# A first norm applied to the products instead of the inputs, and six modulation loads moved into the first FFN

## The edit

The root is taken out of `h`: a tile is multiplied by the gain of its channels alone as soon as it has landed, and the product of `rec` is multiplied by the root per column when the bank is read. The shift goes into column 0 of `h`, and its product comes back as a per-channel bias of `rec`. Loads of x alternate with the chunks of the first modulation. VectorE, no longer ScalarE, reads the banks of `rec`. Of the 20 modulation items 14 stay in the mixer, two stand behind `wout`, three in the first FFN's steps 3 to 5, one in its down product; in steps 3 to 5 the gate's leftover rows are multiplied right behind the gate.

```diff
 (SP)
-            for k in range(KT):
-                sp.dma_start(h[:, k, :], a["x_slots"][:, k, :]).then_inc(x_landed[k], 16)
             for i, x in enumerate(ITEMS):
 ...
+                if x == ("rec", 0) or x[0] == "cmod" and x[1]:
+                    for t in range(2 * x[1], 2 * x[1] + 2):
+                        sp.dma_start(h[:, t, :], a["x_slots"][:, t, :]).then_inc(x_landed[t], 16)
 (order of the mixer's items, PE)
-    for what in ("mod", "mod", "rec 2", "mod", "mod", "rec 3", "mod", "mod", "gates 0", "gates 1", "mod", "rec 4",
-                 "mod", "mod", "mod", "rec 5", "mod", "gates 2", "gates 3", "mod", "rec 6", "mod", "rec 7", "mod",
-                 "gates 4", "gates 5", "mod", "mod", "mod", "gates 6", "gates 7", "mod", "branch 0", "mod", "mod"):
+    for what in ("mod", "rec 2", "rec 3", "gates 0", "gates 1", "mod", "rec 4", "mod", "mod",
+                 "mod", "rec 5", "gates 2", "gates 3", "mod", "rec 6", "mod", "mod", "rec 7",
+                 "gates 4", "gates 5", "mod", "mod", "gates 6", "mod", "mod", "gates 7", "branch",
+                 "mod", "pair 0", "mod", "pair 1"):
 (order of the items)
+    return mixer, [("wout", 0), ("wout", 1)] + BEHIND_WOUT + ffn(0) + [("pool",)] + ffn(1)
 (PE)
-            chunk_modulation(0)
-            chunk_columns(0)
-            warm_up(ident, PAUSE, bank[bank_of(("pos", 6, 0))])
+            first_channels(0)
             for q in range(1, CHUNKS):
+                k = 2 * q
                 chunk_modulation(q)
-                first_channels(2 * q - 2)
+                slot_stats(k)
                 chunk_columns(q)
-                first_channels(2 * q - 1)
-            first_channels(KT - 2)
+                first_channels(k - 1)
+                slot_stats(k + 1)
+                if q < CHUNKS - 1:
+                    first_channels(k)
             first_channels(KT - 1)
+            spread_rstd()
+            first_channels(KT - 2)
 ...
-            warm_up(ident, SHORT_PAUSE, bank[bank_of(("y", "wout", 2))])
+            modulation(*BEHIND_WOUT[0][1:])
             turn(0, range(2))
+            modulation(*BEHIND_WOUT[1][1:])
             ffn(0, "wout", 3)
 (PE, FFN step)
                     for kind in ("gate", "up"):
+                        if kind == "up" and early_left(("gate", layer, s)):
+                            left_halves([0])
 ...
+                    if (layer, s) in MOD_IN_STEP:
+                        modulation(*MOD_IN_STEP[layer, s][1:])
 (ACT)
-                        src = take(act, unit)
-                        act.activation(rec[:, c * CW:(c + 1) * CW], src[:, 0:CW], ACT.Copy).then_inc(freed[bank_of(unit)], 1)
 (DVE)
-            def norm_slots(k):
-                dve.tensor_tensor(h[:, k, :], h[:, k, :], rstd_cols[:, :], ALU.mult).then_inc(normed, 1)
+            def add_position(k):
+                dve.wait_ge(x_landed[k], 16)
 ...
+                dve.tensor_tensor(h[:, k, :], h[:, k, :], pos_all[:, k, :] if k < KS else rec[:, :], ALU.add).then_inc(summed, 1)
+            def gain(k):
+                dve.wait_ge(squared, k + 1)
+                dve.tensor_scalar(h[:, k, 1:NCOL], h[:, k, 1:NCOL], cols[:, KT + k:KT + k + 1], None, ALU.mult)
+                dve.tensor_copy(h[:, k, 0:1], cols[:, k:k + 1]).then_inc(gained, 1)
 (DVE, conv)
+                    for c in range(CT):
+                        src = take(dve, unit)
+                        if c == 0:
+                            dve.tensor_copy(bias, src[:, 0:1])
 ...
+                        ins = dve.tensor_tensor(rec[:, c0:c1], src[:, c0 - c * CW:c1 - c * CW], rstd_cols[:, c0 - FIRST_COL:c1 - FIRST_COL], ALU.mult)
+                        ins.then_inc(freed[bank_of(unit)], 1)
 ...
+                    link(dve.tensor_scalar(bounds, bounds, bias, None, ALU.add))
 (DVE, once, for the window)
-            dve.tensor_tensor(h[:, 0:KS, 0:WIN], h_hi[:, :, W0:WEND].bitcast(F32), h_lo[:, :, W0:WEND].bitcast(F32),
-                              ALU.add).then_inc(window_whole, 1)
+            link(dve.tensor_tensor(h[:, 0:KS, 0:WIN], h_hi[:, :, W0:WEND].bitcast(F32), h_lo[:, :, W0:WEND].bitcast(F32), ALU.add))
+            dve.tensor_tensor(h[:, 0:KS, 0:WIN], h[:, 0:KS, 0:WIN], of_window.to_broadcast([P, KS, WIN]), ALU.mult)
+            link(dve.tensor_tensor(h[:, KS, 0:WIN], h[:, KS, W0:WEND], rstd_cols[:, W0 - FIRST_COL:WEND - FIRST_COL], ALU.mult))
+            dve.tensor_tensor(h[:, :, 0:WIN], h[:, :, 0:WIN], by_channel, ALU.add).then_inc(window_whole, 1)
```

More of the change, by code:

```diff
@@ L45 @@
 KS, KSW = 7, 7 * LB
+SQUARES = 3
 TOK = (NCOL + 3) // 4
@@ L112, in items_in_order, with ffn @@
 def items_in_order():
-    mixer = [("rec", 0)] + [("cmod", q) for q in range(CHUNKS)]
+    mixer = [("cmod", 0), ("rec", 0)] + [("cmod", q) for q in range(1, CHUNKS)]
     for x in MIXER:
[L116 to L119, removed]
+        mixer += {"rec": [x[:2]] if x[-1] == 0 else [], "branch": [("branch", 0), ("branch", 1)], "pair": []}.get(x[0], [x])
+    def ffn(layer):
+        out = []
+        for s in range(NSTEP):
+            out += [("gate", layer, s), ("up", layer, s)] + ([MOD_IN_STEP[layer, s]] if (layer, s) in MOD_IN_STEP else [])
+        for i in range(NSTEP):
+            out += [MOD_IN_DOWN] * (layer == 0 and 4 * i == MOD_TILE) + [("down", layer, i)]
+        return out
+    return mixer, [("wout", 0), ("wout", 1)] + BEHIND_WOUT + ffn(0) + [("pool",)] + ffn(1)
 def units_in_order():
@@ L132, in units_in_order @@
         elif x[0] == "branch":
-            mixer += [("branch", i) for i in range(3)] + pair_units(0) + pair_units(1)
+            mixer += [("branch", i) for i in range(3)]
+        elif x[0] == "pair":
+            mixer += pair_units(x[1])
         elif x == ("mod", *GROUPS[0][-1], 3):
             mixer.append(("mods", 0))
-        elif x == ("mod", *GROUPS[1][-1], 3):
-            mixer.append(("mods", 1))
     def ffn(layer, stage):
@@ L148, in ffn @@
                 out += pair_units(IN_STEP[layer, s])
-        return out + [("hid", layer, NSTEP - 1, 0), ("hid", layer, NSTEP - 1, 1)]
-    chunks = [("cmod", 0), ("cols", 0)] + [(kind, q) for q in range(1, CHUNKS) for kind in ("cmod", "cols")]
-    return ([("pos", k, c) for k in range(KT) for c in range(CT)] + [("stat",)] + [("rstd", j) for j in range(4)] + chunks
+        return out + [("hid", layer, NSTEP - 1, 0), ("hid", layer, NSTEP - 1, 1)] + [("mods", 2)] * (layer == 0)
+    positions = [[("pos", k, c) for c in range(CT)] for k in range(KT)]
+    positions[5] += [("cmod", 0)]
+    positions[KT - 1] += [("cols", 0)]
+    chunks = [(kind, q) for q in range(1, CHUNKS) for kind in ("cmod", "cols")]
+    return (sum(positions, []) + chunks + [("stat",)] + [("rstd", j) for j in range(4)]
             + [("rec", 0, j, c) for j in range(2) for c in range(CT)] + mixer
-            + y("wout") + halves(0) + ffn(0, "wout")
+            + y("wout") + halves(0) + [("mods", 1)] + ffn(0, "wout")
             + y("down0") + [("post", "down0"), ("pre", "pool")] + [("pooled", i) for i in range(3)] + pair_units(4)
@@ L163, with early_left @@
 UNIT = {u: i for i, u in enumerate(UNITS)}
+def early_left(x):
+    return x[0] == "gate" and x[1] == 0 and x[2] >= 3
 def last_reads():
@@ L169, in last_reads @@
     at = {x: i for i, x in enumerate(steps)}
-    last = {"rec": lambda x: ("rec", x[1], 1), "branch": lambda x: ("branch",), "gate": lambda x: ("up",) + x[1:]}
+    last = {"rec": lambda x: ("rec", x[1], 1), "branch": lambda x: ("branch",), "gate": lambda x: ("gate" if early_left(x) else "up",) + x[1:]}
     return [at[last[x[0]](x) if x[0] in last else x] for x in ITEMS]
@@ L190, in banks @@
 def banks():
-    held, out, turn = [0] * 8, {}, 3
+    held, out, turn = [0] * 8, {}, 6
     for u in UNITS:
-        if u[0] in ("mods", "cmod", "stat") or u[0] == "pair" and u[1] > 1 and u[2] == 4:
+        if u[0] == "cmod":
+            b = 6
+        elif u[0] in ("mods", "stat") or u[0] == "pair" and u[1] > 1 and u[2] == 4:
             b = 7
+        elif u[0] == "pos":
+            b = (CT * u[1] + u[2]) % 6
         elif u[0] == "rstd":
-            b = 3 + u[1]
+            b = 7 - u[1] % 2
         elif u[0] == "cols":
@@ L226, in item_freed @@
         last = {"wout": 1, "down": NSTEP - 1}.get(x[0])
-        if last is not None and x[-1] != last or x[0] == "mod" and (x[3] < 3 or x[1:3] not in (GROUPS[0][-1], GROUPS[1][-1])):
+        if last is not None and x[-1] != last or early_left(x) or x[0] == "mod" and (x[3] < 3 or x[1:3] not in [g[-1] for g in GROUPS]):
             used += 1
@@ L315, in program @@
     emb = place("emb", [P, 2, 512], offset["lru"] + 64 + 4096, F32R)
-    squares = place("squares", [P, 4, NCOL], r_high)
-    rstd_cols = place("rstd_cols", [P, NCOL], offset["rec"])
-    token_rstd = place("token_rstd", [P, TOK], r_high + 16 * NCOL)
+    pos_all = place("pos_all", [P, KS, NCOL], r_high)
+    token_rstd = place("token_rstd", [P, TOK], offset["lru"] + 4 * 2080)
```

(165 more changed lines are left out.)

60 lines of the change are left out of this document (25 added, 35 removed).

## The program it belongs to

```python
def layer_forward(x, cond, p, h0):          # layer 0: mixer "rglru", layer 1: "pool"
    sh1, sc1, g1, sh2, sc2, g2 = modulation(cond, p['mod_w'], p['mod_b'])   # silu(cond) @ w + b
    h = rms_norm(x, p['mix_pre_g']) * (1.0 + sc1) + sh1        # rms over the 1024 channels of a token
    y, state = rglru_mixer(h, ...)
    x = x + g1 * rms_norm(y, p['mix_post_g'])
    h = rms_norm(x, p['ffn_pre_g']) * (1.0 + sc2) + sh2
    return x + g2 * rms_norm(swiglu(h, p['ffn_w_in'], p['ffn_w_out']), p['ffn_post_g']), state

def rglru_mixer(h, h0, w_in, ...):
    gate_br, rec = jnp.split(h @ w_in, 2, axis=-1)
    u = centred_depthwise_conv(rec, conv_w, conv_b)            # 4 taps along the tokens
    hf, hb = rglru_direction(u, ..., False), rglru_direction(u, ..., True)   # sigmoid gates, linear scans
    return ((hf + hb) * gelu(gate_br)) @ w_out, states

# latent tokens: x_sample + sine/cosine position embedding, then both layers
```

## The kernel as it stood

| What | us |
|---|---|
| Median of 3 runs (lowest, highest) | 611.46 (610.64, 676.64) |
| The profiled execution's own time | 612.25 |
| Its span, slowest core (core 3) | 610.5 |
| Busy PE / PEld / DVE / ACT | 571.4 / 451.8 / 407.4 / 315.8 |
| DMA moved, mean rate | 158.92 MB, 260 GB/s |
| First tile of `rec` on PE | 45.4 |
| Last tile of `mixed` written (`L1339` DVE) | 282.6 |
| Squares of `wout`'s rows begin (`L1013` ACT) | 294.95 |
| First FFN's first matmul | 303.4 |

### Its profile

How to read it: one execution, slowest core, us unless ns; L and a number is a source line. 1 busy time by engine, 2 the same in 40 slices (tenths; PEclk the granted TensorE clock), 3 DMA queues, 4 the chain that set the end, 5 groups by cost and what they waited for, 6 DMA issues and landing times.

```text
span 610.5 us, 11729 instructions; the slowest of 8 cores (599.3 to 610.5 us)
## 1 busy us (share of the span) xinstructions
PE 571.4 (94%) x4990; PEld 451.8 (74%) x4990; DVE 407.4 (67%) x599; ACT 315.8 (52%) x504; POOL 14.6 (2%) x32
## 2 busy tenths in 40 slices
PE   5799999999999998989799899979988999998997
PEld 5389777887888867873488678957765887888675
DVE  4968553539867877776775657556667758674864
ACT  4723310491474295760675666446655766654653
POOL 1240000000000000000000000000000000000000
PEclk9879999999999999999999999979999999999999
DMA  8999789999998699999938967599269078747941
GB/s 220 321 344 330 257 267 338 330 342 337 317 348 275 200 322 334 347 325 329 311 97 232 286 181 221 139 324 341 73 186 354 14 277 275 271 145 242 328 192 44
DMA packets 49076, 158.92 MB, mean 260 GB/s; under 512 B 1764, under 2 KB 11364, under 8 KB 42304
## 3 DMA queue, kind: packets, MB, share of 16 engines
q1 hardware_dynamic: 48320, 155.85, 77.8%
q0 software_dynamic: 560, 2.08, 1.1%
q10 hardware_dynamic: 144, 0.24, 0.1%
HBM read 157.50 MB, written 0.66 MB: 259 GB/s over the span
## 4 chain that ended last, share of the span: by engine, by line
PE 79%; DMA 9%; DVE 5%; ACT 4%; issue 1%; SPq 1%; DVEq 0%
PE bank L572 15%; PE bank L574 14%; PE bank L573 14%; PE bank L631 9%; PE bank L752 6%; PE bank L540 4%; DMA ring<-in_l_ffn_w_out 4%; PE bank L643 3%; DMA ring<-in_l_ffn_w_in 3%; PE bank L615 3%; DMA h<-in_x_slots 3%; PE bank L587 2%; PE bank L481 1%; PE bank L521 1%; ACT w_hi L1000 1%
## 5 line engine op out<-in xcount | busy, mean ns | idle before, releaser
L1436 DVE TENSOR_TENSOR w_lo<-ring,w_hi 128x1024 fp32r<-128x1024 f32 (+1 forms) x140 | 158.9, 1162 | 79.2 <-ACT w_hi L1000 78.7
L1000 ACT ACTIVATE w_hi<-ring 128x1024 fp32r<-128x1024 f32 (+1 forms) x140 | 137.6, 1009 | 82.1 <-PE bank L574 38.3
L572 PE MATMUL bank<-w_hi,hT_hi 128*128 128x512 f32 (+1 forms) x192 | 74.2, 386 | 2.9 <-DVE hT_lo L1442 2.9
L574 PE MATMUL bank<-w_lo,hT_hi 128*128 128x512 f32 (+1 forms) x192 | 72.9, 380 | 0.0
L573 PE MATMUL bank<-w_hi,hT_lo 128*128 128x512 f32 (+1 forms) x192 | 72.9, 380 | 0.0
L631 PEld LDWEIGHTS bank<-u,ring 128*128 128x128 f32 x512 | 66.9, 193 | 7.7 <-DMA ring<-in_gate_w 3.0
L631 PE MATMUL bank<-u,ring 128*128 128x146 f32 (+1 forms) x512 | 68.1, 295 | 4.1 <-DMA ring<-in_gate_w 2.1
L572 PE MATMUL bank<-h_hi,ring_split 128*128 128x350 f32 x168 | 58.8, 350 | 0.9 <-DVE h_lo L1307 0.9
L573 PE MATMUL bank<-h_hi,ring_split 128*128 128x350 f32 x168 | 54.2, 323 | 0.0
L574 PE MATMUL bank<-h_lo,ring_split 128*128 128x350 f32 x168 | 54.2, 323 | 0.0
L934 ACT ACTIVATE rec<-bank 128x350 f32<-128x350 f32 x24 | 10.0, 460 | 71.2 <-DVE u L1233 51.1
(11 more groups left out here) (170 smaller groups left out, 800.0 us busy)
## 6 DMA issues: line engine op xcount, KB each, us to landing
ring<-in_l_mod_w SPq DMA_DIRECT2D x20, 2048.0 KB, 17.6
ring<-in_l_ffn_w_in SPq DMA_DIRECT2D x20, 2048.0 KB, 14.4
ring<-in_l_ffn_w_out SPq DMA_DIRECT2D x10, 2048.0 KB, 14.9
ring<-in_gate_w SPq DMA_DIRECT2D x8, 2048.0 KB, 15.1
ring<-in_first_mod_w SPq DMA_DIRECT2D x4, 2048.0 KB, 25.3
h<-in_x_slots SPq DMA_DIRECT2D x8, 525.0 KB, 13.9
ring<-in_l_w_in SPq DMA_DIRECT2D x4, 1024.0 KB, 16.2
ring<-in_l_w_in SPq DMA_DIRECT2D x2, 2048.0 KB, 25.8
```

Source lines behind the costliest of these rows:

```text
L572: pe.matmul(out, x_hi, hi, start=first, stop=False)
L574: return pe.matmul(out, x_hi, lo, start=False, stop=final)
L1000: act.activation(w_hi[:, i % NSPLIT, 0:n], src, ACT.Copy).then_inc(hi_ready, 1)
L1436: dve.tensor_tensor(w_lo[:, i % NSPLIT, 0:n], src, w_hi[:, i % NSPLIT, 0:n].bitcast(F32), ALU.subtract).then_inc(lo_ready, 1)
```

## A guess before measuring

It saw three touched stages with different limits: loads at the front, VectorE partly on the mixer's path, a nearly always busy PE in the FFN. 611.5 - 12.5 + 6.5 = 605.5 us; predicted 605, range 597 to 614 (8 in 10).

## Timing with the edit

New time over old: 1.0383, so slower.

The changed kernel takes 633.6 us (median of 8 runs) against 611.4 us, a ratio of 1.0383 with a 95% interval of 1.0355 to 1.0411: slower by 22 us.

A forecast was written before the change was run, and what follows sets the result against it.

The forecast's parts named there:

- The load of the first FFN weights: Before the first FFN: load starts once `wout` is read, near 269 us, takes 8 us; FFN starts about 291, not 303.4.
- The front, 16 us sooner: At the front: multiplying x tiles as they land ends the first two channel tiles' last product at 59 to 60 us.
- a tail of 13 us: At the front: some 13 us of work left after the last needed load lands at 45.4 us.
- The first gates near 86 us: In the mixer: earlier product and five fewer modulation items, 1.8 us each, start the gates near 86 us, not 110.2.
- VectorE's extra work in the mixer, 8 us: In the mixer: bank reads, about 2 us in each of eight convolutions, and 3 us for the window; 8 us on the path.
- The items in the FFN, 7 us: In the first FFN: four added modulation items add 7 us, a little hidden in the wait for down weights.
- The way to a slower kernel, 618 us: FFN steps starve on three loads through four slots while TensorE's clock falls: about 618 us; slower by over 2%: chance 0.13.

## Looking back

### Why the prediction was wrong

The forecast was 605 us within 597 to 614, and the kernel took 633.6 us. The main cause is a load that comes late. The two modulation items set behind `wout`, together with the two halves of `wout`, fill the four ring slots, so the first FFN's first gate weights can only take the slot of `wout`'s first half. (The ring is the set of buffers that the weights stream through.) They were asked for at 284.8 us instead of 269.8 and landed at 295.9 us; ScalarE, which splits them before it squares `wout`'s rows, waited 27.3 us, and TensorE stood idle for 18.9 us. Holding this one load back in the old kernel until `wout`'s first half had been read, and with it the loads queued behind it, cost 19 us (630.0 against 611.0). Moving that load ahead of the two items in the new one made the FFN start 13.8 us sooner, and brought the median span of the cores that kept a mean clock of 0.945 or more from 624.6 to 612.4 us.

The second cause is the three items in the FFN's steps: leaving them out as well took it on to 601.8 us, where the kernel before has 602.1. The two steps make 22.8 us, against 22.5 between the two kernels by the same measure, but the close agreement is in part luck: leaving the items out also drops 5.6 us of matmuls that the old kernel does elsewhere, so up to that much of the loss is not accounted for. The second item behind `wout`, for whose load TensorE waited 4.3 us once the gate went first, is a likely part of it; that was not tested by itself.

- **The load of the first FFN weights.** The forecast saw that it would wait until `wout` had been read, and put that near 269 us with 8 us for the load. Here is the failed step. It put the mixer's last tile near 266 us, which left 3 us for reading `wout`; but `wout`'s main product alone takes 14 us (268.9 to 282.8), and the leftover rows that free the slot come after all of it. The last tile came at 276.2 us and the slot was free at 284.8, 8.6 us later. The load took 11.1 us. A gain of 12.5 us at the FFN's start was forecast, a loss of 8.7 us measured (303.4 to 312.2).
- **The front, 16 us sooner.** Nothing came; this step failed too. The product of the first two channel tiles ended at 75.6 us (75.3 before). The forecast took the loads for the limit and added a tail of 13 us; the work on TensorE was the limit, and it takes 30 us there. The last position products stand behind the first modulation chunk on TensorE, and their copies and 4.3 us of small setup stand ahead of the first addition on VectorE, so x begins to be used at 28.5 us (the rows stand under this list). From there the next modulation chunks, one per pair of tiles, run at 40.4, 50.3 and 60.2 us: 9.9 us a pair, and from 45.4 to 75.6 us TensorE is busy for 29.2 of 30.2 us, as it was for 29.0 of 29.9 us from 45.4 to 75.3 us before. With the norm moved but all 20 items back in the mixer, the gates started at 111.4 us, where the old kernel started them at 110.2.
- **The first gates near 86 us.** The forecast has them there; they came at 101.4 us. The 8.8 us gained are about the five items fewer ahead of them (1.8 us each).
- **VectorE's extra work in the mixer, 8 us.** The size was too large here: from the first gates to the last tile of `mixed` the time grew from 172.4 us (110.2 to 282.6) to 174.8 us (101.4 to 276.2). One item fewer stands in that stretch, and a gate load was waited for there, so the 2.4 us are not VectorE's work alone. One multiplying bank read took 0.51 us, where 0.46 was assumed. With all 20 items back, the mixer's last product before `wout` (the gelu branch) ended 5.6 us late, 1.3 of them from the front.
- **The items in the FFN, 7 us.** Under-sized. The first FFN grew by 11.9 us (145.0 to 156.9) on the slowest cores; with the gate loaded first, leaving out the three step items gave back 10.6 us, of which 5.6 us are matmuls and the rest, by difference, is waiting for loads that share four slots with them.
- **The way to a slower kernel, 618 us.** As its rival the forecast named starving FFN steps and a falling clock. The first is a real part of the loss. The second was small in the changed kernel, whose cores had mean clocks of 0.951 to 0.968 in the profiled run (0.970 to 0.983 before), with part of the drop in the wait itself (0.63 from 284 to 312 us on the slowest core); it did swallow the repair. With the gate loaded first the kernel as a whole stayed at 637.2 us, with pairs of cores at a low clock in every run: 0.80 and 0.81 on cores 0 and 1 from 310 to 450 us in the profiled one.

TensorE and VectorE in the changed kernel's front, in time order:

```profile
19.58 2.91 PE L556 MATMUL bank<-ring,cond 128*32 128x128 f32 x64
22.43 1.23 PE L526 MATMUL bank<-onehot,emb 128*128 128x350 f32 x6
...
24.88 1.35 DVE L1224 TENSOR_SCALAR inject<-const,vec 128x16 f32<-128x16 f32 x8
...
28.49 1.25 DVE L1242 TENSOR_TENSOR h<-h,pos_all 128x1050 f32<-128x1050 f32 x1
```

Why the clock falls in every run with the gate loaded first and with the norm part alone, while the kernel before and the changed one have runs in which no core falls so far, is open; the runs show only that it does. What the whole change would take with the wait repaired and the clock kept on all cores was not measured.

### What to carry to other kernels

When weights stream through a ring, an item put in front of another delays not itself but the item that now inherits a later-read slot: follow each slot to the read that frees it, and ask when that read really ends. An engine that executes in order passes such a wait on to work that had long been ready, as the splitting ahead of the squaring did here. And time gained upstream, 11.5 us here, is lost if the next load cannot start earlier too.

### What the runs showed of the hardware

With the first FFN's gate weights loaded ahead of the two items, cores 0 and 1 were granted 0.927 and 0.932 on average while cores 2 and 3 of the same die kept 0.971 and 0.968; within 310 to 450 us core 0 stood at 0.80 and core 2 at 1.00. With the norm part alone and all 20 items in the mixer, core 0 was granted 0.72 from 284 to 290 us, 1.00 from 290 to 294, 0.90 from 294 to 296 and 0.81 from then on through the first FFN; TensorE had been idle for most of 282 to 284 us and was busy without a break from 284 to 308. A steady 0.81 is neither of the two levels, 1.2 and 2.4 GHz, but lies between them. After its idle 18.9 us in the changed kernel TensorE took 3.30 us for a modulation item's sixteen matmuls that took 1.90 us ahead of them; it was granted 0.52 from 303.5 to 312.1 us, near the lower level. With the gate loaded first, the 140 us from 310 to 450 us held 1,273 matmuls on core 0 and 1,418 on core 2.

The Trainium skill, in "TensorE: Matmul & The Clock Gate", section "Seeing it yourself", names a peak-current limiter that takes the whole die to 13/16 of the clock, 0.81. The trace agrees on the level; here the low clock held one pair of cores while the other pair of the same die kept full clock, so on its reach the measurement decides.
